# Eight-core trunk kernel: the recurrent steps prepare unit block i + 7 instead of i + 6, and the bonus sums go to spare columns of the outputs' PSUM bank, behind the outputs

## Chip, cores and metric

One Trainium2 chip, all 8 of its cores, no traffic between them. The time is device microseconds of the slowest core, and the median over runs is what is compared. Cores 0 to 3 work on the two long sample sequences (two cores each, one of them on the reversed sequence), cores 4 to 7 on four prompt sequences each. All cores run the same program on other data.

## What is computed

The reference is a two-layer trunk. Layer 0 runs a gated short convolution beside a bidirectional RWKV-7 time mixing, layer 1 a bidirectional gated linear attention. The change touches the RWKV-7 part alone. Cut to that:

```python
def _wkv7_scan(r, w, k, kk, a, v, s0):
    def step(s, inp):
        r_t, w_t, k_t, kk_t, a_t, v_t = inp
        s_kk = jnp.einsum('zbhvk,zbhk->zbhv', s, kk_t)
        s = (s * w_t[..., None, :] - s_kk[..., :, None] * (kk_t * a_t)[..., None, :]
             + v_t[..., :, None] * k_t[..., None, :])
        return s, jnp.einsum('zbhvk,zbhk->zbhv', s, r_t)
...
    bonus = jnp.sum(rh[None] * k_mod * r_k, axis=(0, -1))[..., None] * vh
    o_wkv = (gn + bonus.reshape(b, t, WKV_W)) * jax.nn.silu(zw.astype(f32))
```

The recurrence runs in both directions over 2048 positions, in 16 heads of 64 channels. The bonus is one sum per position and head of r times the modified k times a weight, and it multiplies v.

## The kernel before, in words

**Staging.** The program runs through conditioning and norm, convolution, four column groups of the RWKV-7 mixing (c = 0 to 3, 256 channels each, that is four heads), the output projection with the second norm, and the linear attention. Each of the four column groups has three stages. The projections of k, r and v come first. Then comes a prelude, which prepares the first unit blocks. Then come 34 recurrent steps, i = -2 to 31. The instruction order on every engine is written out by hand: `pe_wkv`, `act_wkv`, `dve_wkv` and `pool_wkv` call the same stages, and `pe_step`, `act_step`, `dve_step` and `pool_step` list what an engine does in a step. Each engine runs its list strictly in that order. Semaphore waits hold it where an operand is not there yet (`wait_ge`), or where a PSUM bank has not been read (`claim`).

**Chunks and unit blocks.** A recurrent step handles one chunk of 64 positions for four units at once: two directions z times two head pairs p (`UZ`). Chunk i of the sequence needs operands that are scaled by cumulated decays. They are built in *unit blocks*: block n covers one unit (n % 4) and four chunks (n // 4), that is 256 positions. So four blocks, 4k to 4k + 3, must be ready before chunk 4k can start. One block is built per step:

- TensorE: `pe_lora`, two 128x256 matmuls into bank `PJ`, and later `pe_bonus`, eight matmuls of one column each that sum `PRB`.
- ScalarE: `act_gate` (two Tanh that read `PJ`, L881 and L885), `act_gg` (L894), `act_exps` (two Exp, L905 and L906).
- VectorE: `dve_cum` (an add and the scan, L1057), `dve_b1`, `dve_b2` (one operand, called `bo`, and `PRB`, called `pr`), `dve_bon` (copies or adds the four bonus columns into `BON`).
- GpSimd: `pool_km` (needs L894's result), `pool_opnd` (needs the Exp results; it writes `ff`, `wle`, `ko`, `ao` and last `ro`).

**What a step does.** Step i finishes chunk i (state products `pe_z0`, `pe_u`, `pe_so`), works on the 64x64 triangular inverse of chunk a = i + 1 (levels 2 to 5) and starts chunk b = i + 2 (`pe_scb`, `pe_sck`, `pe_bkt`, levels 0 and 1). It builds unit block n = i + 6. TensorE's order before:

```python
        pe_z0(pe, c, i) if C else None
        pe_scb(pe, c, b) if B else None
        pe_bonus(pe, c, n - 1) if n <= 32 else None
        pe_level(pe, c, a, 2) if A else None
        pe_u(pe, c, i) if C else None
        pe_lora(pe, c, n) if N else None
        pe_sck(pe, c, b) if B else None
```

**Where blocks meet steps.** `pe_scb` (eight matmuls of 64x128) reads the operands of chunk b and so waits for all four blocks of that chunk:

```python
        pe.wait_ge('dve', 'bo', c, 4 * (g // 4) + 3)
        pe.wait_ge('pool', 'ro', c, 4 * (g // 4) + 3)
```

With n = i + 6, the last block that chunk b = 4k needs (4k + 3 = i + 5) is the one that step i - 1 builds. For i = 2, 6, ..., 26 the wait is therefore for the step just before: 7 times in a column group, 28 times in all. The start of a column group is such a place too (b = 0).

**The banks.** `PJ` (bank 0) holds the two lora products, and afterwards, in its columns 0 to 3, the bonus sums. So `pe_bonus` waits for ScalarE's reads of `PJ`, and the next `pe_lora` waits for VectorE's `dve_bon`. `CH1` (bank 2) holds the outputs of chunk i in columns 0 to 255. ScalarE copies them out for i < 16, and VectorE adds them for i >= 16. `SCX` (bank 3) holds first the scb and then the sck product; VectorE multiplies each by a mask (the 128x512 operations), and `pe_sck` waits for the first of the two. The operands are kept in three buffers `OPB`, so block n may be written once the outputs of chunk 4 (n // 4 - 3) + 3 are done (`wait_opb`).

**The prelude.** Before step -2, blocks 0 to 3 are built one after another (`for n in range(4)` in `dve_wkv` and `pool_wkv`, and the same in `pe_wkv` and `act_wkv`). From i = 26 on, the steps have no block to build.

Of the kernel before, what the change touches and what calls it, by code (L numbers as in the profile page):

```python
# [118 lines left out]
def program(nc, ticks):  # L119
# [175 lines left out]
    def claim(pe, bank, by):  # L295

        if freed[bank]:
            pe.wait_ge(*freed[bank])
        freed[bank] = by
# [250 lines left out]
    UZ = [(0, 0), (0, 1), (1, 0), (1, 1)]  # L550
    chunk = lambda z, i: 31 - i if z else i
    HLAM = LAM / 2

    def opnd(u, i):

# [77 lines left out]
        mm(pe, PS[PJ][:, 256:512], W2B[p][:, 2 + z, :], T1[:, 1, blk * 256:(blk + 1) * 256], True, True).then_inc(*pe.tick('lora', c, n))  # L633

    def pe_bonus(pe, c, n):
        claim(pe, PJ, ('dve', 'bon', c, n))
        pe.wait_ge('dve', 'pr', c, n)
        for q in range(4):
            for h in range(2):
                m = mm(pe, PS[PJ][hs(h), q:q + 1], PRB[hs(h), q * 64:(q + 1) * 64], ONEB[hs(h), 0:1], True, True)  # L640
        m.then_inc(*pe.tick('bon', c, n))

    def pe_scb(pe, c, g):
# [84 lines left out]
    def pe_so(pe, c, i):  # L728
        claim(pe, CH0, ('dve', 'dd', c, i))
        pe.wait_ge('act', 'bkt', c, i)  # L730
        for u, (z, p) in enumerate(UZ):
            for h in range(2):
                mm(pe, PS[CH0][hs(h), u * 64:(u + 1) * 64], BKT[i % 3][hs(h), u, 0, :], UU[hs(h), u, :], True, False)
            for h in range(2):
                m = mm(pe, PS[CH0][hs(h), u * 64:(u + 1) * 64], BKT[i % 3][hs(h), u, 1, :], Vs[hs(h), chunk(z, i), p, :], False, True)
        m.then_inc(*pe.tick('ss', c, i))
        claim(pe, CH1, ('act', 'ob', c, i) if i < 16 else ('dve', 'ob', c, i))
        for u, (z, p) in enumerate(UZ):
            o = ((z if i < 16 else 1 - z) * 2 + p) * 64
            for h in range(2):  # L740
                mm(pe, PS[CH1][hs(h), o:o + 64], opnd(u, i)(h, 1), SB[i % 2][hs(h), u, :], True, False)
            for h in range(2):
                mm(pe, PS[CH1][hs(h), o:o + 64], SCB[i % 3][hs(h), u, 64:128], UU[hs(h), u, :], False, False)
            for h in range(2):
                m = mm(pe, PS[CH1][hs(h), o:o + 64], SCK[i % 3][hs(h), u, 64:128], Vs[hs(h), chunk(z, i), p, :], False, True)
        m.then_inc(*pe.tick('oo', c, i))

    def pe_step(pe, c, i):
        a, b, n = i + 1, i + 2, i + 6
        A, B, C, N = a >= 0 and a < 32, b < 32, i >= 0, n < 32  # L750
        pe_z0(pe, c, i) if C else None
        pe_scb(pe, c, b) if B else None
        pe_bonus(pe, c, n - 1) if n <= 32 else None
        pe_level(pe, c, a, 2) if A else None
        pe_u(pe, c, i) if C else None
        pe_lora(pe, c, n) if N else None
        pe_sck(pe, c, b) if B else None
        pe_level(pe, c, a, 3) if A else None
        pe_so(pe, c, i) if C else None
        pe_bkt(pe, c, b) if B else None  # L760
        pe_level(pe, c, a, 4) if A else None
        pe_level(pe, c, b, 0) if B else None
        pe_level(pe, c, a, 5) if A else None
        pe_level(pe, c, b, 1) if B else None
# [15 lines left out]
    def pe_wkv(pe):  # L780
        for a in range(2):
            pe.wait_ge('dma', 'w1', a)
            for t4 in range(4):
                pe_col(pe, 4 * a + t4, WKS[6 + a], t4, ('act' if a == 0 else 'dve', 't1', t4), 't1', a, t4)
        for c in range(4):
            pe.stage(f'w{c}')
            pe_proj_krkk(pe, c)
            pe_proj_v(pe, c)
            pe_end(pe, c - 1) if c else None
            pe_lora(pe, c, 0)  # L790
            for n in range(1, 4):
                pe_lora(pe, c, n)
                pe_bonus(pe, c, n - 1)
            for i in range(-2, 32):
                pe_step(pe, c, i)
        pe.stage('w4')
        pe_end(pe, 3)
# [116 lines left out]
            acopy(act, PP[g % 2][k % 2][:, :, 0:64], ia[:, :, 0:64]).then_inc(*act.tick('pp', c, g, k))  # L914

    def act_step(act, c, i):
        a, b, n = i + 1, i + 2, i + 6
        A, B, C, N = a >= 0 and a < 32, b < 32, i >= 0, n < 32
        if C:
            act.wait_ge('pe', 'z0', c, i)  # L920
            acopy(act, Z0, u4(PS[CH0][:, 0:256], 64)).then_inc(*act.tick('z0', c, i))
        act_pp(act, c, a, 2) if A else None
        if C:
            act.wait_ge('pe', 'uu', c, i)
            acopy(act, UU, u4(PS[CH0][:, 256:512], 64)).then_inc(*act.tick('uu', c, i))
        act_gate(act, c, n) if N else None
        act_pp(act, c, a, 3) if A else None
        act_gg(act, c, n) if N else None
        if B:
            act.wait_ge('pe', 'bkt', c, b)  # L930
            if b < 3 and c:
                act.wait_ge('dve', 'wy', c - 1, 7)
            acopy(act, BKT[b % 3], PS[IA[b % 2]][:].rearrange("p (u o t) -> p u o t", u=4, o=2)).then_inc(*act.tick('bkt', c, b))
        act_pp(act, c, a, 4) if A else None
        if C and i < 16:
            act.wait_ge('pe', 'oo', c, i)
            if c and i == 0:
                act.wait_ge('dve', 'xn', c - 1, 3)
            acopy(act, Oa[:, i:32 - i:31 - 2 * i], PS[CH1][:, 0:256].rearrange("p (k a v) -> p k a v", k=2, a=2)).then_inc(*act.tick('ob', c, i))
        act_pp(act, c, b, 0) if B else None  # L940
        act_exps(act, c, n) if N else None
        act_pp(act, c, b, 1) if B else None

    def act_wkv(act):
# [4 lines left out]
        for c in range(4):  # L949
# [19 lines left out]
            act_end(act, c - 1) if c else None  # L969
            act_gate(act, c, 0)  # L970
            act_gg(act, c, 0)
            for n in range(1, 4):
                act_gate(act, c, n)
                act_gg(act, c, n)
                act_exps(act, c, n - 1)
            act_exps(act, c, 3)
            for i in range(-2, 32):
                act_step(act, c, i)
        act.stage('w4')
# [117 lines left out]
    def dve_bon(dve, c, n):  # L1097
        z, p, blk, bs = blk_of(n)
        b4 = bass.AP(BON, 8 * blk + p, [[128, 128], [2, 4]])
        dve.wait_ge('pe', 'bon', c, n)  # L1100
        if n < 16:
            if n == 0 and c:
                dve.wait_ge('pool', 'bv', c - 1, 3)
            dve.h.tensor_copy(out=b4, in_=PS[PJ][:, 0:4]).then_inc(*dve.tick('bon', c, n))  # L1104
        else:
            dve.wait_ge('dve', 'bon', c, 15)
            tt(dve, b4, b4, PS[PJ][:, 0:4], ALU.add).then_inc(*dve.tick('bon', c, n))

    def fac(i):
        return bass.AP(FT, 2 * (i + 1), [[132, 128], [124 - 4 * i, 2], [1, 2], [0, 64]])  # L1110
# [24 lines left out]
        return ap.rearrange("p (z a) t -> p z a t", z=2)  # L1135

    def dve_step(dve, c, i):
        a, b, n = i + 1, i + 2, i + 6
        A, B, C, N = a >= 0 and a < 32, b < 32, i >= 0, n < 32
        if B:  # L1140
            dve.wait_ge('pe', 'scb', c, b)
            if b < 3 and c:
                dve.wait_ge('dve', 'wy', c - 1, 7)
            tt(dve, z4(SCB[b % 3]), z4(u4(PS[SCX][:], 128)), mkB(), ALU.mult).then_inc(*dve.tick('scb', c, b))
        dve_bon(dve, c, n - 1) if n <= 32 else None
        dve_tk(dve, c, a, 2) if A else None
        if B:
            dve.wait_ge('pe', 'sck', c, b)
# [15 lines left out]
        dve_b1(dve, c, n) if N else None  # L1164
        if C and i >= 16:
            dve.wait_ge('pe', 'oo', c, i)
            dve.wait_ge('act', 'ob', c, 31 - i)
            o = Oa[:, 31 - i:i + 1:2 * i - 31]
            tt(dve, o, o, PS[CH1][:, 0:256].rearrange("p (k a v) -> p k a v", k=2, a=2), ALU.add).then_inc(*dve.tick('ob', c, i))
        dve_b2(dve, c, n) if N else None  # L1170
        dve_tk(dve, c, a, 5) if A else None
        dve_tk(dve, c, b, 1) if B else None

    def dve_wkv(dve):
# [4 lines left out]
        for c in range(4):  # L1179
# [20 lines left out]
            dve_v(dve, c)  # L1200
            for i in range(8) if c else ():
                dve_wy(dve, c - 1, i)
            for n in range(4):
                dve_cum(dve, c, n)
                dve_bon(dve, c, n - 1) if n else None
                dve_b1(dve, c, n)
                dve_b2(dve, c, n)
# [87 lines left out]
        pool.h.tensor_copy(out=OUT[e % 2][:, 128:256], in_=DS[i % 2][:, 128:256]).then_inc(*pool.tick('out', c, e))  # L1295

    def pool_step(pool, c, i):
        a, b, n = i + 1, i + 2, i + 6
        A, B, C, N = a >= 0 and a < 32, b < 32, i >= 0, n < 32
        if B:  # L1300
            s = b % 2
            pool.wait_ge('dve', 'scb', c, b)
            if b >= 2:
                pool.wait_ge('dve', 'tk', c, b - 2, 5)
            elif c:
                pool.wait_ge('dve', 'tk', c - 1, 30 + b, 5)
                pool.wait_ge('dve', 'wy', c - 1, 7)
            tt(pool, TK[s][1], SCB[b % 3][:, :, 0:64], bass.AP(ID2, 0, [[64, 128], [0, 4], [1, 64]]), ALU.add).then_inc(*pool.tick('tk', c, b))
        pool_km(pool, c, n) if N else None
        pool_xs(pool, c, i + 1) if C and i < 31 else None  # L1310
        pool_out(pool, c, i) if C and i % 4 == 3 else None
        pool_opnd(pool, c, n) if N else None

    def pool_wkv(pool):
# [11 lines left out]
        for c in range(4):  # L1326
# [10 lines left out]
                gsc(2) if i == 5 else None  # L1337
            bv(3)
            gsc(3)
            for n in range(4):  # L1340
                pool_km(pool, c, n)
                pool_opnd(pool, c, n)
            pool_xs(pool, c, 0)
# [797 lines left out]
```

## Time and profile before

| | us |
|---|---|
| median of 3 runs | 2409.3 |
| lowest and highest run | 2403.41 and 2496.2 |
| the profiled execution's own time | 2417.93 |
| its span (core 1, the slowest) | 2416.4 |
| spans of the other cores | 2404.3 to 2412.0 |

The profile is of one execution, on its slowest core. Its own time is 8.6 us above the median of the runs shown, and 1.5 us of it lie outside the span. TensorE is busy for 74% of the span, VectorE for 62%, ScalarE for 50%, GpSimd for 43%. Two things help in reading the timeline of the recurrent steps. First, each step has exactly one group of eight matmuls of form 64x128 with a full record that stands alone (`pe_scb`), so the starts of these mark the steps. Second, the number in brackets behind a row is how long the engine stood idle just before it, with the engine and line that released it. Some matmul records are missing from the trace, so a group of 8 may appear as fewer.

### The profile page before, as it was taken

What the parts mean: (1) busy time and instruction counts of PE and PEld (TensorE: products, weight loads), DVE (VectorE), ACT (ScalarE), POOL (GpSimd) and SP (SyncE); (2) the same over time, 40 slices, a digit from 0 to 9 for tenths busy, and PEclk for the clock granted to TensorE, in tenths of its full rate; (3) what the DMA queues carried; (4) which work ended last, traced back from release to release, by engine and by line L of the source; (5) the groups of instructions that cost most, each with busy time, mean ns of one, the idle gap of its engine ahead of it and who ended that gap; (6) DMA issues with size and microseconds to landing.
All of it is one profiled execution on the core that took longest, in us unless ns stands there. A gap on an engine that the chain in (4) does not pass through costs nothing.

```text
span 2416.4 us, 88155 instructions; the slowest of 8 cores (2404.3 to 2416.4 us)
## 1 busy us (share of the span) xinstructions
PE 1779.8 (74%) x35304; PEld 1191.8 (49%) x35304; DVE 1491.6 (62%) x3023; ACT 1210.8 (50%) x2492; POOL 1027.9 (43%) x1395
## 2 busy tenths in 40 slices
PE   1599999676777856767766777785777759798656
PEld 0244444465665545656445666653666634244322
DVE  1576543376786556776646677665677775566446
ACT  2332211466664456665535666444676633465443
POOL 0433320465562356564336566343565540235220
PEclk9999999877787967787886687796686879899868
DMA  9366435010000002000001100000000054410402
GB/s 255 105 134 140 77 84 142 2 26 14 6 9 12 5 7 34 10 8 8 8 5 18 28 8 8 12 5 2 6 17 8 6 119 150 70 36 27 122 9 87
DMA packets 40834, 110.61 MB, mean 46 GB/s; under 512 B 4304, under 2 KB 10960, under 8 KB 37232
## 3 DMA queue, kind: packets, MB, share of 16 engines
q1 hardware_dynamic: 28288, 73.90, 9.7%
q0 software_dynamic: 12144, 31.07, 8.2%
q8 instruction: 286, 4.69, 0.8%
q14 instruction: 116, 0.95, 0.1%
HBM read 110.85 MB, written 25.17 MB: 56 GB/s over the span
## 4 chain that ended last, share of the span: by engine, by line
PE 52%; issue 13%; ACT 12%; DVE 11%; POOL 8%; DMA 3%; ACTq 0%; DVEq 0%; SPq 0%; POOLq 0%
PE ps L273 52%; POOL E L287 5%; ACT E L277 5%; DVE E L287 3%; DMA E<-ada 3%; DVE E L290 2%; DVE G L287 1%; DVE T L1588 1%; ACT E L905 1%; POOL G L287 1%; POOL T L287 1%; POOL FT L287 1%; ACT E L906 1%; DVE HT L281 1%; DVE E L284 1%
## 5 line engine op out<-in xcount | busy, mean ns | idle before, releaser
L273 PE MATMUL ps<-E 64*64 64x64 bf16 (+1 forms) x22592 | 760.3, 220 | 290.0 <-ACT E L277 115.5
L273 PEld LDWEIGHTS ps<-E 64*64 64x64 bf16 x22592 | 664.8, 130 | 379.3 <-issue 373.1
L277 ACT ACTIVATE E<-ps 128x512 bf16<-128x512 f32 (+2 forms) x1088 | 534.7, 520 | 481.1 <-PE ps L273 467.9
L287 POOL TENSOR_TENSOR E<-G,E 128x256 f32<-128x256 bf16 (+2 forms) x276 | 235.3, 853 | 419.4 <-ACT E L894 337.0
L287 DVE TENSOR_TENSOR E<-ps,E 128x256 bf16<-128x256 f32 (+1 forms) x704 | 303.3, 443 | 139.4 <-PE ps L273 126.4
L287 DVE TENSOR_TENSOR E<-ps,CB 128x512 bf16<-128x512 f32 (+1 forms) x400 | 229.4, 600 | 167.1 <-PE ps L273 166.0
L273 PE MATMUL ps<-G,E 64*64 64x64 bf16 (+1 forms) x3544 | 298.4, 230 | 35.5 <-DVE BON L1104 13.6
L273 PE MATMUL ps<-HT,E 128*128 128x512 bf16 x1216 | 272.0, 385 | 30.6 <-ACT E L277 12.5
L273 PEld LDWEIGHTS ps<-G,E 64*64 64x64 bf16 (+1 forms) x3544 | 207.4, 127 | 64.9 <-issue 53.2
L273 PE MATMUL ps<-HT,G 128*128 128x512 bf16 x832 | 204.2, 398 | 6.0 <-ACT E L866 5.1
L273 PEld LDWEIGHTS ps<-HT,E 128*128 128x128 bf16 x1216 | 119.2, 99 | 177.7 <-issue 42.5
L287 POOL TENSOR_TENSOR E<-E,FT 128x256 f32<-128x256 f32 x128 | 108.9, 850 | 73.0 <-DVE E L287 67.3
L273 PEld LDWEIGHTS ps<-HT,G 128*128 128x128 bf16 x832 | 81.4, 101 | 118.6 <-issue 41.7
L273 PE MATMUL ps<-IDB,E 64*64 64x64 bf16 (+1 forms) x2656 | 89.7, 207 | 64.8 <-DVE E L287 52.1
L290 DVE SCALAR_TENSOR_TENSOR E<-E 128x256 bf16<-128x256 f32 x128 | 56.9, 445 | 127.4 <-ACT E L906 126.9
L287 POOL TENSOR_TENSOR E<-E,ID 128x256 bf16<-128x256 bf16 x128 | 85.2, 666 | 90.2 <-DVE E L287 38.1
L287 POOL TENSOR_TENSOR FT<-E,MSK 128x4 f32<-128x4 f32 x128 | 54.2, 424 | 155.1 <-ACT E L906 154.3
L273 PEld LDWEIGHTS ps<-IDB,E 64*64 64x64 bf16 (+1 forms) x2656 | 71.6, 122 | 90.3 <-issue 88.6
L273 PE MATMUL ps<-OB,E 128*128 128x512 bf16 x512 | 111.3, 379 | 0.9 <-DVE G L290 0.9
L277 ACT ACTIVATE G<-ps 128x512 bf16<-128x512 f32 (+1 forms) x138 | 68.4, 500 | 72.0 <-PE ps L273 71.0
L1057 DVE TENSOR_TENSOR_SCAN E<-CB,E 128x256 f32<-128x256 bf16 x128 | 96.2, 751 | 13.2
L287 POOL TENSOR_TENSOR E<-E 128x256 bf16<-128x256 f32 x128 | 102.2, 799 | 0.0
(176 smaller groups left out, 2680.9 us busy)
## 6 DMA issues: line engine op xcount, KB each, us to landing
E<-ada SPq DMA_DIRECT2D x48, 512.0 KB, 6.4
x<-G SPq DMA_DIRECT2D x48, 256.0 KB, 2.3
G<-xT SPq DMA_DIRECT2D x8, 1024.0 KB, 22.2
E<-ewt POOLq DMA_DIRECT2D x32, 256.0 KB, 9.3
G<-ewt POOLq DMA_DIRECT2D x32, 256.0 KB, 4.4
G<-x SPq DMA_DIRECT2D x8, 1024.0 KB, 8.7
E<-ewout POOLq DMA_DIRECT2D x2, 2048.0 KB, 17.0
o_wkv<-E SPq DMA_DIRECT2D x32, 128.0 KB, 1.7
```

The lines of the kernel that those rows point to most:

```text
L273: return pe.h.matmul(out, lhsT, rhs, start=start, stop=stop)
L277: return act.h.activation(out=out, in_=in_, func=ACT.Copy)
L281: return e.h.tensor_scalar(out=out, in0=a, scalar1=s1, scalar2=s2, op0=op0, op1=op1)
L284: return e.h.tensor_scalar(out=out, in0=a, scalar1=s1, scalar2=None, op0=op0)
L287: return e.h.tensor_tensor(out=out, in0=a, in1=b, op=op)
L290: return e.h.scalar_tensor_tensor(out=out, in0=a, scalar=s, in1=b, op0=op0, op1=op1)
L905: act.h.activation(out=EN[0][:, :, 1:65], in_=cs, func=ACT.Exp, scale=-HLAM).then_inc(*act.tick('en', c, n))
L906: act.h.activation(out=EN[1][:, :, 1:65], in_=cs, func=ACT.Exp, scale=HLAM).then_inc(*act.tick('ep', c, n))
L1057: dve.h.tensor_tensor_scan(out=CSU, data0=CB[:, B_RS:B_RS + 256], data1=TH, initial=0.0, op0=ALU.mult, op1=ALU.add).then_inc(*dve.tick('cs ...
L1588: dve.h.tensor_tensor_scan(out=Ta[:], data0=CB[:, B_RST:B_RST + 512], data1=Tb[:], initial=0.0, op0=ALU.mult, op1=ALU.add).then_inc(*dve.t ...
```

## The change

A constant `LEAD = 7` takes the place of 6 on all engines: step i builds unit block n = i + 7, and the prelude builds blocks 0 to 4 instead of 0 to 3. The bonus sums no longer go to `PJ` but to columns 256 to 259 of `CH1`. On TensorE `pe_bonus` moves from behind `pe_scb` to behind `pe_so`, whose last products are the outputs of chunk i in the same bank. On VectorE `dve_bon` moves from behind the first masked product to behind `dve_b2`. The waits follow the bank: `pe_lora` no longer waits for `dve_bon`, `pe_so` waits for the bonus copy of the step before, and the two readers of the outputs wait for the bonus matmuls that now stand behind the outputs.

```diff
+    LEAD = 7
...
     def pe_bonus(pe, c, n):
-        claim(pe, PJ, ('dve', 'bon', c, n))
+
+        if n or c:
+            pe.wait_ge('dve', 'bon', *((c, n - 1) if n else (c - 1, 31)))
+        if n < LEAD and c:
+            pe.wait_ge('dve', 'ob', c - 1, 31)
+        elif n < LEAD:
+            pe.wait_ge('dve', 'x1', 5, 3)
         pe.wait_ge('dve', 'pr', c, n)
         for q in range(4):
             for h in range(2):
-                m = mm(pe, PS[PJ][hs(h), q:q + 1], PRB[hs(h), q * 64:(q + 1) * 64], ONEB[hs(h), 0:1], True, True)
+                m = mm(pe, PS[CH1][hs(h), 256 + q:257 + q], PRB[hs(h), q * 64:(q + 1) * 64], ONEB[hs(h), 0:1], True, True)
...
         claim(pe, CH1, ('act', 'ob', c, i) if i < 16 else ('dve', 'ob', c, i))
+        pe.wait_ge('dve', 'bon', c, min(i + LEAD - 2, 31))
...
     def pe_step(pe, c, i):
-        a, b, n = i + 1, i + 2, i + 6
+        a, b, n = i + 1, i + 2, i + LEAD
...
         pe_scb(pe, c, b) if B else None
-        pe_bonus(pe, c, n - 1) if n <= 32 else None
...
         pe_so(pe, c, i) if C else None
+        pe_bonus(pe, c, n - 1) if n <= 32 else None
         pe_bkt(pe, c, b) if B else None
...
             pe_lora(pe, c, 0)
-            for n in range(1, 4):
+            for n in range(1, LEAD - 2):
...
             act.wait_ge('pe', 'oo', c, i)
+            act.wait_ge('pe', 'bon', c, i + LEAD - 1)
...
         dve.wait_ge('pe', 'bon', c, n)
+        if LEAD - 1 <= n < LEAD + 15:
+            dve.wait_ge('act', 'ob', c, n - LEAD + 1)
...
             dve.wait_ge('pe', 'oo', c, i)
+            dve.wait_ge('pe', 'bon', c, min(i + LEAD - 1, 31))
...
         dve_b2(dve, c, n) if N else None
+        dve_bon(dve, c, n - 1) if n <= 32 else None
         dve_tk(dve, c, a, 5) if A else None
```

How the rows move on the engines. In the rows below `ps` is PSUM, `E` and `G` are the two big SBUF buffers, `ONEB` the column of ones of the bonus sums, `BON` their destination, `w0` the semaphores of the first column group. On TensorE, step 1 of the first column group, from `pe_scb` on, before:

```order
L273 MATMUL ps<-E 64x128 x8
L273 MATMUL ps<-ONEB,E 64x1 [waits dve_w0]
L273 MATMUL ps<-ONEB,E 64x1 x7
L273 MATMUL ps<-E 64x64 [waits act_w0]
L273 MATMUL ps<-E 64x64 x15
L273 MATMUL ps<-E 64x64 [waits dve_w0]
L273 MATMUL ps<-E 64x64 x7
L273 MATMUL ps<-E 64x64 [waits act_w0]
L273 MATMUL ps<-E 64x64 x7
L273 MATMUL ps<-G,E 128x256 [waits dve_w0]
L273 MATMUL ps<-G,E 128x256
L273 MATMUL ps<-E 64x128 x8
```

and the same place now:

```order
L273 MATMUL ps<-E 64x128 x8
L273 MATMUL ps<-E 64x64 [waits act_w0]
L273 MATMUL ps<-E 64x64 x15
L273 MATMUL ps<-E 64x64 [waits dve_w0]
L273 MATMUL ps<-E 64x64 x7
L273 MATMUL ps<-E 64x64 [waits act_w0]
L273 MATMUL ps<-E 64x64 x7
L273 MATMUL ps<-G,E 128x256 x2
L273 MATMUL ps<-E 64x128 [waits dve_w0]
L273 MATMUL ps<-E 64x128 x7
```

The eight bonus matmuls and their wait for VectorE are gone from between `pe_scb` and level 2. The wait for VectorE that stood on `pe_lora` (128x256) now stands on `pe_sck` (64x128), behind it. On VectorE, around the end of a step and the start of the next one, before:

```order
L290 SCALAR_TENSOR_TENSOR E<-E,VEC,OB 128x256
L287 TENSOR_TENSOR E<-ps,E 128x256 x2
L287 TENSOR_TENSOR E<-ps,CB 128x512
L1104 COPY BON<-ps 128x4
L287 TENSOR_TENSOR E<-ps,E 128x256
L287 TENSOR_TENSOR E<-ps,CB 128x512
```

and now:

```order
L290 SCALAR_TENSOR_TENSOR E<-E,VEC,OB 128x256
L1115 COPY BON<-ps 128x4
L287 TENSOR_TENSOR E<-ps,E 128x256 x2
L287 TENSOR_TENSOR E<-ps,CB 128x512
L287 TENSOR_TENSOR E<-ps,E 128x256
L287 TENSOR_TENSOR E<-ps,CB 128x512
```

The bonus copy has moved ahead of the two additions that end a step. They are the last pieces of levels 5 and 1. On VectorE at the end of the prelude, now, from the scan of block 3 up to the first step:

```order
L1066 SCALAR_TENSOR_TENSOR E<-CB,E 128x256
L1115 COPY BON<-ps 128x4
L290 SCALAR_TENSOR_TENSOR E<-E,G 128x256
L290 SCALAR_TENSOR_TENSOR E<-E 128x256
L290 SCALAR_TENSOR_TENSOR E<-E,VEC,OB 128x256
L284 TENSOR_SCALAR E<-E 128x256
L1066 SCALAR_TENSOR_TENSOR E<-CB,E 128x256
L1115 COPY BON<-ps 128x4
L290 SCALAR_TENSOR_TENSOR E<-E,G 128x256
L290 SCALAR_TENSOR_TENSOR E<-E 128x256
L290 SCALAR_TENSOR_TENSOR E<-E,VEC,OB 128x256
L287 TENSOR_TENSOR E<-E,FT 128x256
```

The last six rows ahead of the one that reads `FT` are block 4, which stood inside step -2 before.

## Rows read from the trace of the kernel before

**Rows 1.** The page: busy time by engine (us, share of span, instructions), and the chain; a group of part 5.
```profile
PE 1779.8 (74%) x35304; PEld 1191.8 (49%) x35304; DVE 1491.6 (62%) x3023; ACT 1210.8 (50%) x2492; POOL 1027.9 (43%) x1395
...
PE 52%; issue 13%; ACT 12%; DVE 11%; POOL 8%; DMA 3%; ACTq 0%; DVEq 0%; SPq 0%; POOLq 0%
...
L287 POOL TENSOR_TENSOR E<-G,E 128x256 f32<-128x256 bf16 (+2 forms) x276 | 235.3, 853 | 419.4 <-ACT E L894 337.0
```

**Rows 2.** Window of the second group's recurrence, core 1: busy us by engine, PE clock, DMA share.
```profile
876.00:1157.00 281.00, 201.81 (x6945) 175.17 (x6947) 198.28 (x491) 175.84 (x401) 156.45 (x242) 0.76 0.08 15
```

**Rows 3.** Timeline of PE: the scb matmuls of nine steps (start, us, work, idle before).
```profile
513.09 0.41 PE L273 MATMUL ps<-E 64*64 64x128 bf16 x8 [1.64 <-POOL E L287]
...
550.95 0.64 PE L273 MATMUL ps<-E 64*64 64x128 bf16 x8 [2.01 <-POOL E L287]
...
558.29 0.41 PE L273 MATMUL ps<-E 64*64 64x128 bf16 x8
...
574.67 0.41 PE L273 MATMUL ps<-E 64*64 64x128 bf16 x8
...
586.23 0.64 PE L273 MATMUL ps<-E 64*64 64x128 bf16 x8 [2.01 <-POOL E L287]
...
729.20 0.64 PE L273 MATMUL ps<-E 64*64 64x128 bf16 x8 [2.46 <-POOL E L287]
...
736.70 0.41 PE L273 MATMUL ps<-E 64*64 64x128 bf16 x8
...
1355.40 0.64 PE L273 MATMUL ps<-E 64*64 64x128 bf16 x8
...
1364.84 0.64 PE L273 MATMUL ps<-E 64*64 64x128 bf16 x8
```

**Rows 4.** What PE waited for, 876 to 1157 us (us in total, times, longest).
```profile
PE ps L273 <- POOL E L287: 20.5, 8, 5.5
...
PE ps L273 <- DVE E L290: 6.0, 14, 0.5
```

**Rows 5.** Timeline, all engines, end of one step and start of the next.
```profile
1037.67 0.75 DVE L287 TENSOR_TENSOR E<-ps,E 128x256 bf16<-128x256 f32 x2
...
1037.89 0.37 PE L273 MATMUL ps<-ONEB,E 64*64 64x1 bf16 x8
...
1038.10 1.10 PE L273 MATMUL ps<-E 64*64 64x64 bf16 x32
...
1038.33 0.68 DVE L287 TENSOR_TENSOR E<-ps,CB 128x512 bf16<-128x512 f32 x1
...
1038.93 0.15 DVE L287 TENSOR_TENSOR BON<-BON,ps 128x4 f32<-128x4 f32 x1
...
1039.16 0.42 DVE L287 TENSOR_TENSOR E<-ps,E 128x256 bf16<-128x256 f32 x1
...
1039.22 0.59 PE L273 MATMUL ps<-G,E 128*128 128x256 bf16 x2
...
1039.74 1.54 PE L273 MATMUL ps<-E 64*64 64x128 bf16 x42
```

**Rows 6.** Timeline of the third prelude: ACT of blocks 2 and 3, then PE's first scb.
```profile
1267.92 0.60 ACT L894 ACTIVATE E<-E,HW 128x256 f32<-128x256 f32 x1 [0.18 <-POOL E L287]
1268.43 0.40 ACT L905 ACTIVATE E<-E 128x256 f32<-128x256 f32 x1
...
1272.33 0.42 ACT L905 ACTIVATE E<-E 128x256 f32<-128x256 f32 x1 [3.20 <-POOL E L287]
...
1276.06 0.64 PE L273 MATMUL ps<-E 64*64 64x128 bf16 x8 [5.49 <-POOL E L287]
```

**Rows 7.** Windows: busy us by engine, PE clock in the third column from the end.
```profile
375.00:395.00 20.00, 20.00 (x94) 9.09 (x93) 8.38 (x12) 0.00 (x0) 0.00 (x0) 1.00 0.65 220
...
909.00:913.00 4.00, 1.53 (x55) 1.45 (x49) 2.03 (x6) 0.76 (x2) 3.03 (x5) 0.55 0.01 4
...
1355.00:1364.00 9.00, 7.44 (x218) 6.54 (x215) 6.22 (x16) 5.88 (x14) 6.35 (x11) 0.50 0.21 31
```

More of the change, by code:

```diff
@@ L916, in act_step @@
     def act_step(act, c, i):
-        a, b, n = i + 1, i + 2, i + 6
+        a, b, n = i + 1, i + 2, i + LEAD
         A, B, C, N = a >= 0 and a < 32, b < 32, i >= 0, n < 32
@@ L971, in act_wkv @@
             act_gg(act, c, 0)
-            for n in range(1, 4):
+            for n in range(1, LEAD - 2):
                 act_gate(act, c, n)
@@ L975, in act_wkv @@
                 act_exps(act, c, n - 1)
-            act_exps(act, c, 3)
+            act_exps(act, c, LEAD - 3)
             for i in range(-2, 32):
@@ L1103, in dve_bon @@
                 dve.wait_ge('pool', 'bv', c - 1, 3)
-            dve.h.tensor_copy(out=b4, in_=PS[PJ][:, 0:4]).then_inc(*dve.tick('bon', c, n))
+            dve.h.tensor_copy(out=b4, in_=PS[CH1][:, 256:260]).then_inc(*dve.tick('bon', c, n))
         else:
             dve.wait_ge('dve', 'bon', c, 15)
-            tt(dve, b4, b4, PS[PJ][:, 0:4], ALU.add).then_inc(*dve.tick('bon', c, n))
+            tt(dve, b4, b4, PS[CH1][:, 256:260], ALU.add).then_inc(*dve.tick('bon', c, n))
     def fac(i):
@@ L1137, in dve_step @@
     def dve_step(dve, c, i):
-        a, b, n = i + 1, i + 2, i + 6
+        a, b, n = i + 1, i + 2, i + LEAD
         A, B, C, N = a >= 0 and a < 32, b < 32, i >= 0, n < 32
@@ L1144, in dve_step @@
             tt(dve, z4(SCB[b % 3]), z4(u4(PS[SCX][:], 128)), mkB(), ALU.mult).then_inc(*dve.tick('scb', c, b))
-        dve_bon(dve, c, n - 1) if n <= 32 else None
         dve_tk(dve, c, a, 2) if A else None
@@ L1202, in dve_wkv @@
                 dve_wy(dve, c - 1, i)
-            for n in range(4):
+            for n in range(LEAD - 2):
                 dve_cum(dve, c, n)
@@ L1297, in pool_step @@
     def pool_step(pool, c, i):
-        a, b, n = i + 1, i + 2, i + 6
+        a, b, n = i + 1, i + 2, i + LEAD
         A, B, C, N = a >= 0 and a < 32, b < 32, i >= 0, n < 32
@@ L1339, in pool_wkv @@
             gsc(3)
-            for n in range(4):
+            for n in range(LEAD - 2):
                 pool_km(pool, c, n)
```

## The prediction, as it was made before the changed kernel had run

> **What bounds the kernel now.** I read the page's busy shares and its chain first [rows 1]. TensorE is busy for 74% of the span and no engine is full; the chain is TensorE for 52% and passes through the three others and through issue time. So the reader sees a kernel that is held by a loop over engines, not by one engine's work. The window over one recurrence says the same: in 281 us TensorE is busy for 201.81 and VectorE for 198.28, at a mean granted clock of 0.76 [rows 2].
>
> Then I took the starts of `pe_scb` in the timeline as marks of the steps [rows 3]. From 513.09 to 729.20 there are 24 steps, 9.00 us each on the mean. They are not alike. From 550.95 the next start comes after 7.3 us, then two steps take 16.4 together (8.2 each), and the fourth takes 11.6 and ends with TensorE idle for 2.01 us until GpSimd lets it go. That is the place where the code predicts a wait: every fourth step `pe_scb` needs the block that the step before has built, and the last thing written of it is GpSimd's `ro`. The table of waits over one group says how much: 20.5 us in 8 waits for GpSimd, of which about 5.5 is the start of a group (one such start has 5.49) [rows 4, 6] and the other seven make 15.0, or 2.15 us each. The mean and each single wait agree.
>
> Last I followed one ordinary step from block to next step [rows 5]: VectorE's two additions at 1037.67, the first masked product at 1038.33, the bonus copy at 1038.93, then TensorE's `pe_lora` at 1039.22 and only then `pe_sck` at 1039.74.
>
> **The change part by part.** I sum against the profiled execution's own 2417.9 us; the median shown is 8.6 lower.
>
> *The wait every fourth step goes.* With n = i + 7 the block needed at step i was built in step i - 2, so GpSimd has a whole step more, some 8 us, for a wait of 2.15. There are 7 x 4 = 28 such places. If all of the idle time turns into time, the gain is 28 x 2.15 = 60 us. The bounds come from the steps. From above: four steps at 8.2 make 32.8 against 4 x 9.00 = 36.0, so 3.2 per place, 90 us. From below: the step behind a wait is 0.9 us shorter than an ordinary one (7.3 against 8.2 [rows 3]), since the other engines used the pause to get ahead, and that is given back: 2.15 - 0.9 = 1.25 per place, 35 us. I take 60, between the two and equal to the wait itself. What is late next is the ordinary loop of a step, which has no wait for GpSimd in it.
>
> *The new place of the bonus sums, on the loop.* Freed: the first masked product ends at 1038.33 + 0.68 = 1039.01, and `pe_sck`, which needs its bank, starts at 1039.74, because the bonus copy and `pe_lora` stand between [rows 5]. Now `pe_lora` waits for no copy, can run under the masked product, and `pe_sck` can start about 0.1 behind it: 0.6 us earlier. Added, in two places. VectorE's copy costs 1039.16 - 1038.93 = 0.23, and it now stands between `pr` and the additions, for which TensorE's level 2 waits. TensorE's eight bonus matmuls cost 1038.10 - 1037.89 = 0.21, and now stand between the outputs and `pe_bkt`, for which ScalarE waits. Net 0.6 - 0.23 - 0.21 = 0.16 freed; with the wait of `pe_bonus` for `pr`, which also goes (6.0 us over a group's 14 waits, 0.43 each, partly inside what I counted [rows 4]), I take 0.2 a step. Bonus sums stand in 28 steps of each group (i = -2 to 25), so 112 steps: 22 us less. Bounds: 0.6 a step if both additions lie under other work, 67 us less; 0.44 a step the other way if the freed 0.6 is hidden by another wait, 49 us more. That bound is a loss, and I keep it.
>
> *The added waits.* `pe_so` waits for the bonus copy of step i - 1. That copy stands ahead of level 5's addition on VectorE, which `pe_u` of the same step waits for anyway, so it costs nothing; if that cover were gone, the outputs, `pe_bkt` and both ends of levels 4 and 5 would queue behind it. The readers of the outputs (ScalarE for i < 16, VectorE after) wait for the bonus matmuls. On both engines they stand behind work that needs `pe_bkt` or level 4, which TensorE issues behind the bonus sums: nothing. VectorE's copy waits for ScalarE's copy of the outputs, which ScalarE finishes ahead of its two Exp, and `dve_b2` needs these already: nothing. No DMA queue is passed: GpSimd's weight loads keep their places in its step.
>
> *One more block in the prelude.* A block there costs 3.9 us where the Exp only waits for GpSimd's last block (1268.43 to 1272.33 [rows 6]). Where the next gate stands ahead of it, L894 waits for GpSimd too, the released row being 1267.92. Block 3's Exp now has the next gate ahead of it, which I estimate at 1.3 us later: GpSimd's product that reads the gate (0.85 on the page's mean, with other forms in it [rows 1]) and the 0.5 from L894's start to the Exp's [rows 6]. The first `pe_scb` needs only block 3, so it is late by this 1.3, not by a whole block. But VectorE's first masked product now queues behind block 4. For that I add 0.7, making 2 us a group and 8 in all. Bounds: 0, if step -2, which has 5.49 us of idle TensorE ahead of it and less of block 4's work inside it, makes it up; and 5.3 a group (the 3.9 plus this 1.3), 21 us.
>
> *One more step without a block at the end.* Such a step takes 736.70 - 729.20 = 7.5 against 8.2 [rows 3]: 0.7 x 4 = 3 us less (0 to 4).
>
> Sum: -60 - 22 + 8 - 3 = -77, so 2417.9 - 77 = 2341 for an execution like the profiled one, and 8.6 less for the median: **2332 us**.
>
> **The clock.** In the window around one of the waits, 909 to 913, the granted clock is 0.55, close to the lower level of 1.2 GHz, with TensorE busy for 1.53 of 4 us [rows 7]. But from 1355 to 1364 it is 0.50 with TensorE busy for 7.44 of 9 us, so the lower level is not bound to the waits alone, and I count no gain from the clock beyond the steps' mean. By the Trainium skill (TensorE: Matmul & The Clock Gate, Part 1) idleness halves the clock and activity brings it back; by that rule filling the waits would also speed up the matmuls behind them, the second rival below. The first of these windows agrees, the second doesn't plainly. The same page warns of a limit that speaks against denser matmuls on all cores: 13/16 of the clock once three cores of a die are dense. No row shows it: with TensorE busy for 20.00 of 20 us the clock is 1.00 [rows 7]. By that rule the matmuls would run at 1.95 GHz and a small part of the gain would go; by the row nothing, and the sum goes by the row.
>
> **The rivals.**
> *The bonus's new place costs more than it frees.* TensorE's order makes ScalarE wait for `pe_bkt`, and VectorE's copy delays level 2. For it: the freed 0.6 needs `pe_sck` to be what holds the step. Against: `pe_sck` starts in the rows right behind `pe_lora` with VectorE's second masked product waiting. With 0.2 lost a step: 2341 + 22 + 22 = 2385, less 8.6: 2376 us.
> *The clock stays up as well.* Waits go and fewer steps run at the lower level. Taking the upper bound of the first part, 90 us, and 0.3 a step for the second, 34: 2417.9 - 90 - 34 + 8 - 3 - 8.6 = 2290 us. Against: the busy window at 0.50.
> *Slower: the clock stays down.* The step at granted clock 0.50 takes 1364.84 - 1355.40 = 9.4 us [rows 3, 7], with no wait in it. If busier recurrences ran all the time at 1.2 GHz, all steps would take 9.4 against a mean of 9.00: 128 x 0.4 = 51 us more, and 8 for the prelude: 2468 us. It decides from the point where the mean granted clock of a recurrence, 0.76 now, falls below about 0.6. Against: 558.29 to 574.67, the ordinary steps, have a matmul group of 0.41, not 0.64, so busy steps do get 2.4 GHz.
> *The wait is not removed.* GpSimd might run late by more than a step. Its busy time in a recurrence is 156.45 of 281 us [rows 2], so it can't fall a step behind. Only the second part and the ends would count: 2417.9 - 22 + 8 - 3 - 8.6 = 2392 us.
>
> **How the numbers follow.** Forecast 0.60; bonus's place costs 0.17; clock stays up 0.15; clock stays down 0.04; wait not removed 0.04. A measurement of this kernel can tell about 2% from no change, that is 48 us: faster means under 2361. The forecast's own range is 2300 to 2365. The range that should hold 8 times in 10 reaches to the second case below and nearly all of the first above: 2295 to 2378. Faster: nearly all of the forecast (0.58), the clock case (0.15) and a third of the bonus case (0.06), 0.79. Within 2%: the rest of these two, and the wait not removed, 0.17. Slower 0.04.
>
> **What would show it.** In the changed profile the starts of `pe_scb` should come 8.0 to 8.2 us apart with no fourth step longer. TensorE's waits for GpSimd in a recurrence should be one, at its start. `pe_lora` should have no idle time from `BON`, and `pe_sck` should follow the first masked product by about 0.1. The first `pe_scb` of a group should come some 1 to 2 us later behind the prelude's start, and steps -2 and -1 together no longer than now. Wrong would be: 28 waits still there, ordinary steps longer than 8.4, ScalarE idle longer ahead of `BKT`, or a mean granted clock in the recurrences under 0.7.

## The result, and the profile after

The changed kernel is faster by 1.4%: 2374.5 us median of its runs, lowest 2367.8, and a ratio of 0.986 to the kernel before (95% interval 0.982 to 0.989), some 34 us. In a second comparison the ratio was 0.985 (0.983 to 0.986), some 37 us. The forecast was 2332 us with a range of 2295 to 2378, and faster by over 2% with a chance of 0.79. The direction and the main mechanism came. The size is less than half of what was forecast (34 to 37 us of 77), and the change is clear of noise but under 2%. The new median is 42 us above the forecast figure and lies just inside the range. In some executions the cores of one die, or of both, run slower, whatever the kernel (two of the four of the kernel before here, which lift its median to 2433 us), so all ratios and intervals are of undisturbed runs alone; its two undisturbed runs took 2403 and 2409 us.

The page of the profiled execution (2367.8 us, core 7, the slowest), busy time and chain:

```profile
PE 1770.8 (75%) x35304; PEld 1184.0 (50%) x35304; DVE 1492.7 (63%) x3023; ACT 1222.0 (52%) x2492; POOL 1029.4 (44%) x1395
...
PE 54%; DVE 13%; issue 13%; ACT 12%; POOL 4%; DMA 2%; DVEq 0%; ACTq 0%; SPq 0%; POOLq 0%
```

The busy times are nearly those of before. The chain's share of GpSimd fell from 8% to 4% [rows 1]. What TensorE waited for in the second column group, its start included (us in total, times, longest):

```profile
PE ps L273 <- ACT E L277: 32.0, 68, 0.8
PE ps L273 <- DVE E L290: 19.2, 4, 5.7
PE ps L273 <- issue: 17.7, 21, 1.7
PE ps L273 <- DVE E L287: 15.4, 26, 2.1
PE ps L273 <- POOL E L287: 1.8, 1, 1.8
```

One wait for GpSimd is left, the one at the group's start. The seven others are gone, as the forecast said [rows 4]. The four waits for L290 are those of the prelude. The ordinary steps did not become the 8.0 to 8.2 us that was forecast. In the list below, two operations on VectorE, the state scaling of step 3 and of step 27, stand 24 steps apart. The first pair is of the first column group, the second of the second group:

```profile
518.50 0.42 DVE L287 TENSOR_TENSOR E<-E,FT 128x256 bf16<-128x256 f32 x1
...
718.89 0.42 DVE L287 TENSOR_TENSOR E<-E,FT 128x256 bf16<-128x256 f32 x1
...
899.46 0.43 DVE L287 TENSOR_TENSOR E<-E,FT 128x256 bf16<-128x256 f32 x1
...
1106.58 0.42 DVE L287 TENSOR_TENSOR E<-E,FT 128x256 bf16<-128x256 f32 x1
```

That is 200.4 and 207.1 us for 24 steps, 8.35 and 8.63 each. The other two groups have 8.55 and 8.42, so the mean is 8.49. The same marks give 8.95 in the kernel before. So a step became 0.46 us shorter, 11 us in 24 steps of a group. Six of a group's seven waits lie between these marks, so that is 1.85 us a place, where the forecast had 2.15.

Taken over all cores and groups, these marks show more. In the kernel before, every fourth of the 24 steps, the one with the wait, takes 10.45 us, and the other three take 8.43 on the mean. In the changed kernel the 24 steps take 8.47, and none of the four kinds stands out. The gain lies in the step with the wait, and the ordinary step is as long as it was.

One ordinary step after, the answer to [rows 5]:

```profile
1016.38 0.15 DVE L287 TENSOR_TENSOR BON<-BON,ps 128x4 f32<-128x4 f32 x1
1016.45 0.75 DVE L287 TENSOR_TENSOR E<-ps,E 128x256 bf16<-128x256 f32 x2
...
1017.12 0.68 DVE L287 TENSOR_TENSOR E<-ps,CB 128x512 bf16<-128x512 f32 x1
1017.35 0.62 PE L273 MATMUL ps<-E 64*64 64x64 bf16 x16 [0.55 <-DVE E L287]
...
1017.90 0.39 PE L273 MATMUL ps<-G,E 128*128 128x256 bf16 x2
...
1018.22 0.95 PE L273 MATMUL ps<-E 64*64 64x128 bf16 x42
...
1018.74 1.02 DVE L287 TENSOR_TENSOR E<-ps,CB 128x512 bf16<-128x512 f32 x2 [0.34 <-PE ps L273]
...
1019.61 0.27 PE L273 MATMUL ps<-ONEB,E 64*64 64x1 bf16 x8
```

The reader is to see three things. The bonus copy at 1016.38 holds the additions back by 0.07, not by the 0.23 that was forecast. TensorE now idles 0.55 us ahead of the second half of level 2, waiting for VectorE's addition. And `pe_lora` (128x256) still stands behind that level, so `pe_sck` starts at 1018.22, which is 0.42 behind the end of the masked product (1017.12 + 0.68), where the forecast said 0.1.

The prelude of the third group, ScalarE's Exp of blocks 2, 3 and 4, then TensorE's first scb and VectorE's first masked product, the answer to [rows 6]:

```profile
1241.08 0.40 ACT L913 ACTIVATE E<-E 128x256 f32<-128x256 f32 x1
...
1246.46 0.40 ACT L913 ACTIVATE E<-E 128x256 f32<-128x256 f32 x1
...
1250.36 0.42 ACT L913 ACTIVATE E<-E 128x256 f32<-128x256 f32 x1 [3.20 <-POOL E L287]
1250.41 0.63 PE L273 MATMUL ps<-E 64*64 64x128 bf16 x8 [1.81 <-POOL E L287]
...
1252.26 0.68 DVE L287 TENSOR_TENSOR E<-ps,CB 128x512 bf16<-128x512 f32 x1
```

Block 3's Exp comes 5.4 us behind block 2's instead of 3.9, 1.5 later. The masked product comes 1.85 behind the first scb. On the mean of all cores and groups, counted from VectorE's first scan of the group, the first scb comes 1.5 us later than before (23.7 against 22.2) and the first masked product 3.1 later (26.0 against 22.9). Steps -2 and -1 together take 14.1 us, and took 14.9.

### The profile page after: what moved, and what is told of

It reads as the page before. It is cut to its first block, busy times and chain, and to the rows that moved or that the text cites. A ratio compares the mean times of both kernels' runs of the same rounds, so it can differ in the third digit from the quotient of the medians.

```text
span 2366.3 us, 87868 instructions; the slowest of 8 cores (2358.1 to 2366.3 us)
## 1 busy us (share of the span) xinstructions
PE 1770.8 (75%) x35304; PEld 1184.0 (50%) x35304; DVE 1492.7 (63%) x3023; ACT 1222.0 (52%) x2492; POOL 1029.4 (44%) x1395
## 4 chain that ended last, share of the span: by engine, by line
PE 54%; DVE 13%; issue 13%; ACT 12%; POOL 4%; DMA 2%; DVEq 0%; ACTq 0%; SPq 0%; POOLq 0%
PE ps L273 54%; ACT E L277 6%; DVE E L287 5%; DVE E L290 3%; POOL E L287 2%; DMA E<-ada 2%; DVE G L287 1%; DVE T L1600 1%; DVE E L284 1%; POOL T L287 1%; DVE HT L281 1%; POOL G L287 1%; ACT E L913 0%; ACT E L902 0%; DVE RSG L1734 0%
## 5 line engine op out<-in xcount | busy, mean ns | idle before, releaser
L273 PE MATMUL ps<-E 64*64 64x64 bf16 (+1 forms) x22592 | 751.9, 219 | 264.8 <-ACT E L277 130.4
L277 ACT ACTIVATE E<-ps 128x512 bf16<-128x512 f32 (+2 forms) x1088 | 543.9, 521 | 436.6 <-PE ps L273 421.9
L290 DVE SCALAR_TENSOR_TENSOR E<-E 128x256 bf16<-128x256 f32 x128 | 57.5, 449 | 143.6 <-ACT E L914 142.8
```

The costliest lines, as they stand in the source:

```text
L273: return pe.h.matmul(out, lhsT, rhs, start=start, stop=stop)
L277: return act.h.activation(out=out, in_=in_, func=ACT.Copy)
L290: return e.h.scalar_tensor_tensor(out=out, in0=a, scalar=s, in1=b, op0=op0, op1=op1)
```

## The experiments

Eleven kernels ran in three sets, one of them in two sets. The runs of one set share the chip and the runs of the kernel before; ratios are to that, with 95% intervals. One per cent is about 24 us. The changed kernel was in the first set alone, so the last column goes over the kernel before where a run is of another set (from pe_lora early on). The kernel that ran in two sets differed by 0.004 between them, 9 us, so small differences between sets tell little.

| run | ratio | interval | against the changed kernel (0.985) |
|---|---|---|---|
| changed kernel again | 0.985 | 0.983 to 0.986 | |
| lead only | 0.984 | 0.982 to 0.985 | same |
| bonus moved only | 1.000 | 0.997 to 1.003 | |
| wait put back | 1.002 | 1.001 to 1.004 | 43 us slower |
| pe_lora early | 0.974 | 0.969 to 0.978 | 26 us faster |
| the same, bonus behind pe_bkt | 0.968, again 0.972 | 0.963 to 0.972, 0.970 to 0.973 | 32 to 41 us faster |
| bonus sums twice | 0.997 | 0.994 to 0.999 | 29 us slower |
| lead 8 | 0.989 | 0.985 to 0.994 | 12 us slower, intervals overlap |
| bonus behind pe_bkt only | 0.982 | 0.979 to 0.985 | can't be told |
| copy later | 0.973 | 0.971 to 0.974 | (0.972 without it) |
| copy later and prelude order | 0.968 | 0.966 to 0.969 | (0.973 without the order) |

**The yardstick.** The changed kernel, no edit.

> The changed kernel once more, as the yardstick of this set. Ratio to the kernel before as already seen, 0.982 to 0.989. Both theories need it: T1 (the 28 waits for GpSimd gave the gain, the bonus's new place gave nothing) and T2 (the waits gave 2 us each as counted, and the bonus's new place took some of it back).

Ratio 0.985.

**Lead only, and bonus only.** The change has two parts. The first run takes the kernel before and changes the lead alone; the second takes the changed kernel with the lead set back.

```diff
 # lead only, on the kernel before (all four engines)
-        a, b, n = i + 1, i + 2, i + 6
+        a, b, n = i + 1, i + 2, i + 7
...
-            for n in range(1, 4):
+            for n in range(1, 5):
 # bonus only, on the changed kernel
-    LEAD = 7
+    LEAD = 6
```

> Lead 7 alone: the bonus sums stay in bank PJ, ahead of level 2, as before. T1: the same time as the changed kernel, within 5 us, and some 40 us under the kernel before. T2: faster than the changed kernel by 10 to 40 us, since the two additions to the loop (0.44 us a step) are gone. If the bonus's new place does help as forecast (0.2 us a step), this one is about 22 us slower than the changed kernel.

> Lead 6 as before, only the bonus sums moved behind the outputs and into their bank. The waits for GpSimd every fourth step stay. T1: the kernel before's time within 5 us. T2: slower than before by 10 to 40 us. By the forecast's term: 22 us faster than before.

Measured 0.984 and 1.000. T1 is right: the lead gives the whole gain, and the bonus's new bank and place give nothing that can be told, within 7 us either way. T2's 10 to 40 us do not show, nor do the forecast's 22 us.

**The wait put back.** This prices the wait by itself.

```diff
         pe.wait_ge('pool', 'ro', c, 4 * (g // 4) + 3)
+        if g % 4 == 0 and 4 <= g <= 24:
+            pe.wait_ge('pool', 'ro', c, g + 4)
```

> The changed kernel with an artificial wait: at every fourth step (6 places in a group, 24 in all) the scb product waits for GpSimd's last write of the block that the step before has built. By the forecast a place is worth 2.15 us, so 52 us slower than the changed kernel. If an ordinary step runs ahead during the pause and gives the rest back, a place is worth 1.3 us or less, 30 us or less.

Ratio 1.002 against 0.985: 0.0177 x 2420 = 43 us for 24 places, 1.8 us a place, as the 1.85 from the steps. TensorE's waits on core 3, second column group with its start:

```profile
PE ps L273 <- POOL E L287: 16.3, 7, 2.6
```

One of the seven is the group's start, which has 1.8 in the changed kernel. The other six make 14.5 us, 2.4 each, while a place costs 1.8. So a part of each pause is given back by the other engines, which get ahead, but more of it stays than the expectation's 1.3.

**pe_lora early.** In the changed kernel `pe_lora` no longer needs the bonus copy, but it was left in its place behind level 2 and `pe_u`.

```diff
         pe_scb(pe, c, b) if B else None
+        pe_lora(pe, c, n) if N else None
         pe_level(pe, c, a, 2) if A else None
         pe_u(pe, c, i) if C else None
-        pe_lora(pe, c, n) if N else None
         pe_sck(pe, c, b) if B else None
```

> The changed kernel with pe_lora moved ahead of level 2, into the idle time in which TensorE waits for VectorE's addition of level 1. Theory A: the 0.6 us that the forecast called freed was not freed, because pe_lora still stands behind level 2 and pe_u, which wait for that addition, so pe_sck starts 0.4 behind the masked product; then this move gives 0.2 to 0.4 us in each of 100 steps, 20 to 40 us under the changed kernel. Theory B: pe_sck's start does not hold the step at all (ScalarE's copies or TensorE's own length do): no change, within 5 us.

Ratio 0.974, 26 us under the changed kernel, intervals apart: theory A. The step in its timeline, all engines:

```profile
1004.88 0.41 PE L273 MATMUL ps<-E 64*64 64x128 bf16 x8
...
1005.23 0.39 PE L273 MATMUL ps<-G,E 128*128 128x256 bf16 x2
...
1006.04 0.68 DVE L287 TENSOR_TENSOR E<-ps,CB 128x512 bf16<-128x512 f32 x1
...
1007.39 1.02 DVE L287 TENSOR_TENSOR E<-ps,CB 128x512 bf16<-128x512 f32 x2 [0.20 <-PE ps L273]
```

From the first masked product's start to the second's it is 1.35 us here and 1.62 in the changed kernel's step above, both at a granted clock of 1.00. Over all steps of the two traces the mean distance is 1.57 against 1.84 us.

There is a rival: an earlier `pe_lora` also lets ScalarE's gate and Exp come earlier, for which VectorE's `dve_b2` waits. The traces of all cores speak against it. VectorE's idle time that ends with that Exp is 0.89 us a step here and 0.87 in the changed kernel, while its idle time ahead of the masked products fell from 0.62 to 0.17. Whether `pe_lora` could have gained as much with the bonus sums still in its bank was not run.

**The bonus behind pe_bkt,** with and without `pe_lora` early.

```diff
         pe_so(pe, c, i) if C else None
-        pe_bonus(pe, c, n - 1) if n <= 32 else None
         pe_bkt(pe, c, b) if B else None
+        pe_bonus(pe, c, n - 1) if n <= 32 else None
```

> As the one before, and the bonus matmuls behind pe_bkt instead of ahead of it, so that ScalarE's copy of BKT is not held up by them. If the bonus matmuls ahead of pe_bkt cost the step their 0.2 us: 22 us under the one before. If ScalarE has slack there: the same within 5 us.

> The changed kernel with one edit: the bonus matmuls behind pe_bkt instead of ahead of it; pe_lora stays where it is. Doubling the bonus matmuls cost 29 us, so they lie on the loop. If that is because pe_bkt, and ScalarE's copy of it, waits for them: 10 to 25 us under the changed kernel. If TensorE's own length holds the step: within 5 us, since the same matmuls are still there.

> Yardstick: pe_lora early and the bonus behind pe_bkt, once more; ratio to the kernel before 0.963 to 0.972 as seen.

With `pe_lora` early it came to 0.968 and, in another set, 0.972, against 0.974 for `pe_lora` early alone. Without it 0.982 against 0.985. Both point the same way, by 5 to 15 us, and none of the intervals are apart. The traces point there too: VectorE's idle time for ScalarE's Exp fell from 0.87 and 0.89 us a step to 0.77 in both. It stays open all the same whether it is `pe_bkt` that the bonus sums hold up; if it is, that is 5 to 15 of the 29 us that a second set of them costs (next).

**The bonus sums twice.**

```diff
-        for q in range(4):
+        for q in [*range(4)] * 2:
             for h in range(2):
                 m = mm(pe, PS[CH1][hs(h), 256 + q:257 + q], ...)
```

> The changed kernel with every bonus sum computed twice: eight more one-column matmuls a block, same result. If they lie on the loop at their new place: 0.2 us x 112 = 22 us slower than the changed kernel. If they lie beside other work: within 5 us.

Ratio 0.997 against 0.985, 29 us slower: 0.26 us for each of 112 blocks. The eight matmuls lie on the loop, at a little more than the 0.21 read from [rows 5]. The mean granted clock also fell, to 0.819 on both dies, from 0.837 to 0.845 in the changed kernel:

```profile
die 0 (median of its cores): 2406.7 us, clock 0.819
die 1 (median of its cores): 2405.6 us, clock 0.819
```

How much of the 29 us is the matmuls' own time and how much the clock was not separated by a run. The traces of all cores allow an estimate. Steps that ran at the full granted clock throughout take 7.96 us here, and 7.77 and 7.83 in the changed kernel's two profiled executions. All steps take 8.84, against 8.47 and 8.52. So by this estimate 0.13 to 0.19 us a step is the matmuls' own at the full clock, about half of what was added, and the rest goes with the lower clock.

**Lead 8.**

```diff
-    LEAD = 7
+    LEAD = 8
```

> Lead 8: one more block in each prelude, one step more without a block at the end, and no wait that lead 7 has not removed already. By the forecast's terms for the ends (2 us more a group for the prelude, 0.7 less at the end): 5 us slower than the changed kernel. If a prelude block costs its whole 4 to 5 us: 13 to 18 us slower.

12 us slower, 3 us a group, between the two expectations; the interval is wide, so neither is excluded. The traces say where it goes. From VectorE's first scan of a group to its first masked product it takes 22.9 us in the kernel before, 26.3 with the lead only, 26.0 in the changed kernel and 31.7 with lead 8, on the mean of all cores and groups. So the fifth block costs a group's start 3.1 to 3.4 us, and the sixth 5.7, its whole length. The mean step is 8.45 us with lead 8, no longer than with lead 7.

**The copy later, and the prelude's order,** both on the version with `pe_lora` early and the bonus behind `pe_bkt`. The kernel with the prelude's order also has the copy later, so it is to be compared with that one.

```diff
 # copy later, dve_step
         dve_tk(dve, c, a, 2) if A else None
+        dve_bon(dve, c, n - 2) if i >= -1 and n <= 33 else None
...
-        dve_bon(dve, c, n - 1) if n <= 32 else None
 # prelude order, act_wkv
             for n in range(1, LEAD - 2):
+                act_exps(act, c, n - 1) if n == 4 else None
                 act_gate(act, c, n)
                 act_gg(act, c, n)
-                act_exps(act, c, n - 1)
+                act_exps(act, c, n - 1) if n < 4 else None
```

> As the yardstick, and VectorE's bonus copy moved out of the end of the step to behind level 2's addition of the next one, where VectorE waits for pe_sck. The forecast gave the copy 0.23 us on the loop: 26 us under the yardstick. By the timeline of the changed kernel the additions start only 0.07 behind the copy: then 8 us under it, or nothing that can be told.

> As the yardstick, and in the prelude ScalarE does block 3's Exp ahead of block 4's gate. By the forecast's 1.3 us for that queueing: 4 x 1.3 = 5 us under the yardstick. If the first steps catch it up: the same within 3 us.

The copy is worth nothing (0.973 and 0.972). That rules out the forecast's 0.23 us on the loop, in this version; the 0.07 that the timeline shows is within what can't be told. The prelude's order gives 12 us, 0.968 (0.966 to 0.969) against 0.973 (0.971 to 0.974), intervals apart. It is 3 us a group, more than the 1.3 expected. In the traces a group's first masked product comes 1.7 us earlier (24.4 against 26.1 behind the first scan). ScalarE's Exp of blocks 2, 3 and 4 in that kernel, and TensorE's first scb:

```profile
1230.73 0.40 ACT L913 ACTIVATE E<-E 128x256 f32<-128x256 f32 x1
...
1234.64 0.42 ACT L913 ACTIVATE E<-E 128x256 f32<-128x256 f32 x1 [3.20 <-POOL E L287]
...
1238.57 0.42 ACT L913 ACTIVATE E<-E 128x256 f32<-128x256 f32 x1 [1.73 <-POOL E L287]
...
1238.62 0.64 PE L273 MATMUL ps<-E 64*64 64x128 bf16 x8 [1.81 <-POOL E L287]
```

Both distances are 3.9 us now, where the changed kernel has 5.4 and 3.9. This version is the fastest: 2340.3 us median, 3.2% under the kernel before (and 1.8% under the changed kernel, over the kernel before).

## Why the prediction was right in its mechanism and wrong in its size

**The waits for GpSimd: right, a little too dear.** They are gone, and the lead alone carries the whole gain. The term was 60 us for 28 places, 2.15 each. The wait put back costs 1.8 a place, so 50 us. The forecast saw that a pause is partly given back (its lower bound of 1.25) and then took the full wait. The 0.9 that it read as given back came from one step.

**The bonus's new place: the step that failed.** It was to free 0.6 us, cost 0.44 and give 22 us; bonus only gave 0. Of the cost, eight more matmuls took 0.26 us, the lower clock included, against a term of 0.21. The copy costs next to nothing, against 0.23. The freed part was the term that failed, for two reasons. First, the forecast said that `pe_lora` "can run under the masked product". The order on TensorE does not allow that: `pe_lora` stands behind level 2, which waits for VectorE's addition until just ahead of the masked product. The rows of the order in the section on the change showed it. Moving `pe_lora` ahead of level 2 then gave 26 us. That this is about what the forecast had booked for the change itself is chance, as its 22 was a net figure with a copy cost that is not there. Second, the step it was read from was one at the low clock. The windows of the kernel before, the second of which holds the step of [rows 5]:

```profile
1030.00:1032.00 2.00, 1.70 (x71) 1.33 (x65) 1.42 (x5) 1.53 (x4) 1.96 (x4) 1.00 0.04 8
1038.00:1041.00 3.00, 2.97 (x84) 2.46 (x83) 2.02 (x6) 1.83 (x5) 2.26 (x4) 0.50 0.03 6
```

In the first window, one step earlier and at the full clock, the two masked products of the kernel before are 1.73 us apart:

```profile
1030.02 0.68 DVE L287 TENSOR_TENSOR E<-ps,CB 128x512 bf16<-128x512 f32 x1
...
1031.75 1.02 DVE L287 TENSOR_TENSOR E<-ps,CB 128x512 bf16<-128x512 f32 x2 [0.58 <-PE ps L273]
```

In the step of [rows 5], at the low clock, it was 2.15:

```profile
1040.48 1.02 DVE L287 TENSOR_TENSOR E<-ps,CB 128x512 bf16<-128x512 f32 x2 [0.90 <-PE ps L273]
```

The changed kernel's 1.62 at the full clock is 0.1 less than the 1.73. Worked out over the 128 steps of a trace, the mean distance is 2.06 us before, 1.84 after, 2.04 with the lead only and 1.85 with the bonus moved only; of the steps at the full clock alone it is 1.76 before and 1.48 after. So the new order did free 0.2 to 0.3 us there, less than half of the 0.6, and something took the same amount back. The bonus matmuls ahead of `pe_bkt` are of that size (0.2 to 0.26), and with the bonus moved only, VectorE's idle time for ScalarE's Exp is up from 0.78 to 0.91 us a step. That these cancel is argued from the sizes; that the sum is nothing is measured.

**The ordinary step.** The forecast took 8.2 us from two steps of one quad, and expected 8.0 to 8.2. With no waits in it the mean step is 8.49 on the profiled core. The two steps were short ones: the steps without a wait took 8.43 in the kernel before as well.

**The ends: 8 us for the prelude, nearer 13.** Block 3's Exp came 1.5 us later and so did the first scb (the term said 1.3). The first masked product queued for 1.6 more behind block 4, where the forecast had 0.7, so 3.1 in all instead of 2. The sum with these sizes nearly closes: 50 us for the waits, 0 for the bonus, 4 x 3.1 to 3.4 = 13 for the prelude, and the forecast's 3 for the blockless steps, which no run priced, give -40, against -34 and -37 measured.

**The clock.** No rival on the clock came. The mean granted clock went from 0.829 and 0.831 on the two dies to 0.845 and 0.837; within the 24 steps of the groups it went from 0.77 to 0.79. The window of dense work from 375 to 395 us shows 1.00 as before [rows 7]. Kernels here in which TensorE waits less have the higher mean, 0.856 with `pe_lora` early and the bonus behind `pe_bkt`; with the wait put back it is 0.832 on die 0, where the changed kernel of the same set has 0.840. The one with more matmuls has 0.819 on both dies. By the Trainium skill (TensorE: Matmul & The Clock Gate, Part 1) idleness halves the clock. The trace agrees for the waits. Why more small matmuls should lower the clock, no run here shows.

**The other checks.** The added waits cost nothing that can be told: lead only, which has none of them, is no faster, and in the second group's recurrence TensorE has no wait for `BON` left. Before, it had six there, 1.9 us in all. So `pe_lora` has no idle time ahead of it from `BON` any more, as was said. The first scb came 1.5 us later, and steps -2 and -1 together no longer, as was said too. `pe_sck` follows the first masked product by 0.42 and not by 0.1, which is the freed part that failed.

## What to carry to other kernels

When a wait on an in-order engine is taken off an instruction, look at what else stands ahead of that instruction in its queue. The wait was taken off `pe_lora`, and nothing that can be told was gained until `pe_lora` was moved ahead of the instruction that waits for something else. Take the distances for a sum from the mean over all steps, or at least from steps at one granted clock, and not from one step. A longer lead is paid once at each start: look at the prelude's order too, where here one swap gave 12 us.

## What was not expected of the hardware

Eight matmuls of one column, which do next to no arithmetic, cost 0.26 us of the step when they were added a second time, 29 us in 112 blocks, in a kernel in which TensorE is busy for three quarters of the time. By the estimate above about half of it goes with the clock. And the mean granted clock was lower with more of them: 0.819 with twice the bonus sums, 0.837 to 0.845 in the changed kernel. Both dies showed it. The cause is open.
